# First forget-attention keys on unnormalised x, and a new order of operands, gates, values and gate sums

### What is the reference?

```python
x  = x + sqrelu_mlp(rmsnorm(x, norm_ff_g[0]), ff_w1[0], ff_w2[0])     # up0, down0
kv = rmsnorm(x, kv_norm_g) @ kvf_w          # keys k, values v, gate logits f (16 heads)
c  = cumsum(log_sigmoid(f + fgate_b))       # over the tokens: the gate sums
h  = rmsnorm(x, norm_mix_g[1])              # same root mean square, another gain
x  = x + fox_attention(h, fox_wq, fox_wo, k, v, c)
# rmsnorm(x, g) = x * rsqrt(mean(x*x) + eps) * g ; scores are q k / 8 + c_q - c_k, causal
```

### Which lines change?

The fox norm becomes an "early" one: while `down0` runs, `hA` is filled with x times the gain alone. `first_keys` multiplies it with the first key chunk, and VectorE scales the result by `rstd` at its eviction (`fk`, no low sum to add). `hB` now holds the normalised operand of gates and values, and `hA` is then filled again with that of the queries: the operands trade places, and there are three fillings in place of two. Gates and values of a pair come one after the other; the gate sums stand inside the query chunk, after its second pair. The dummy matmuls behind the norm go, the split of the first value chunk's low part moves ahead of the last tile of x, and ScalarE's split of the second key chunk (`split_hi(STAGE["foxk0"], RING, RING)`) moves behind the last query pair.

```diff
-EARLY = [("gu1", "ffa", 2), ("gu2", "ffb", 2)]
+EARLY = [("foxk0", "fox", 1), ("gu1", "ffa", 2), ("gu2", "ffb", 2)]
-... ("fox", 2), ...            # NORMS: fillings of operands
+... ("fox", 3), ...
-SINGLE = ["fox", "mixn"]
+SINGLE = ["mixn"]
+NEGC_AT = 1
 # TensorE
-            _, fox_gates = linear("foxf", hA, None, steps=True)
+            first_keys(0)
+            norm_sums("fox", sums_left["fox"])
+            for p in range(1, PAIRS):
+                first_keys(p)
+            _, fox_gates = linear("foxf", hB, pair_ready(nb + PAIRS), steps=True)
             for p in range(PAIRS):
-                fox_chunk("k0")(0, 0, pair=p)
                 fox_gates(0, 0, pair=p)
-            fox_chunk("v0")(0, 0)
-            pe.wait_ge(S("logf_ready"), 1)
-            ...
-            mm.then_inc(S("negc_made"), 1)
-            fox_chunk("q0")(0, 0)
+                fox_chunk("v0")(0, 0, pair=p)
+            for p in range(PAIRS):
+                fox_chunk("q0")(0, 0, pair=p)
+                if p == NEGC_AT:
+                    pe.wait_ge(S("logf_ready"), 1)
+                    ...
+                    mm.then_inc(S("negc_made"), 1)
 # ScalarE
-            residual("down0", "fox", [hA])
-            norm_hi("fox", hB, 1, pairs=[0, 1])
+            residual("down0", "fox", [hA, hB])
             ...
             linear("foxk0", split=False)
             linear("foxf", width=HEADS, split=False)
+            norm_hi("fox", hA, 2, pairs=[0])
+            log_sigmoid(small[:, 0, :], small[:, 1, :], small[:, 2, :], "fgate_z", 1)
+            norm_hi("fox", hA, 2, pairs=[1])
+            linear("foxv0", split=False)
+            norm_hi("fox", hA, 2, pairs=[2, 3])
             split_hi(STAGE["foxk0"], RING, RING)
-            norm_hi("fox", hB, 1, pairs=[2, 3])
-            log_sigmoid(small[:, 0, :], small[:, 1, :], small[:, 2, :], "fgate_z", 1)
-            linear("foxv0", split=False)
 # VectorE
+                    if name == "down0" and known == st.chunks - 1:
+                        split_lo(st, c + AHEAD, known + AHEAD)
+                        ahead = False
-            feed_forward("up0", "down0")
-            norm("fox", x, [(hA, lambda kt: col("kv", kt))])
+            feed_forward("up0", "down0", operand=("fox", hA, lambda kt: col("kv", kt)))
+            def first_keys():
+                st = STAGE["foxk0"]
+                wait("chunk_done", st.base + 1)
+                V.tensor_tensor(fk[:, 0:2, :], acc[:, st.acc_base % 2, :, 0:T], spread(rstd[:], 2),
+                                ALU.mult).then_inc(S("acc_summed"), 1)
+            norm_apply("fox", x, hB, lambda kt: col("kv", kt), 1, beside={2: first_keys})
             def fox_queries(pairs):
-                norm_apply("fox", x, hB, lambda kt: col("mix1", kt), 1, pairs=pairs)
+                norm_apply("fox", x, hA, lambda kt: col("mix1", kt), 2, pairs=pairs)
-            fox_queries([0, 1])
-            fox_chunk("k0", split=False)
+            split_lo(STAGE["foxk0"], AHEAD, AHEAD)
             linear("foxf", ...)
             ...
-            fox_queries([2, 3])
+            fox_queries([0, 1])
             wait("fgate_z_ln", 3)
             ...
-            split_lo(STAGE["foxk0"], AHEAD, AHEAD)
             fox_chunk("v0", split=False)
+            fox_queries([2, 3])
```

More of the change, by code:

```diff
@@ L53 @@
 NATIVE = ["pw1", "memk0", "memv0"]
-EARLY = [("gu1", "ffa", 2), ("gu2", "ffb", 2)]
+EARLY = [("foxk0", "fox", 1), ("gu1", "ffa", 2), ("gu2", "ffb", 2)]
 EARLY_NORMS = [norm for _, norm, _ in EARLY]
+SHIFTED = ["ffa", "ffb"]
 COLUMNS = [
@@ L155, in ring_of @@
     return s.ring + n - s.base
-NORMS = [("mix0", 0), ("mem", 0), ("memq0", 1), ("ff0", 1), ("fox", 2), ("memq1", 1),
+NORMS = [("mix0", 0), ("mem", 0), ("memq0", 1), ("ff0", 1), ("fox", 3), ("memq1", 1),
          ("ff1", 1), ("ffa", 2), ("mixn", 1), ("ffb", 2), ("final2", 0)]
@@ L166 @@
 TILED_NORMS = ["memq0", "ff0", "fox", "ff1", "ffa", "mixn", "ffb", "final2"]
-TILED_OPERANDS = ["memq0", "ff0", "ff1"] + EARLY_NORMS
+TILED_OPERANDS = ["memq0", "ff0", "fox", "ff1"] + SHIFTED
 FOLLOWS = {"pw2": "memq0", "memo0": "ff0", "down0": "fox", "foxo": "memq1", "memo1": "ff1", "down1": "ffa",
@@ L677, in early_linear @@
                 ready = pair_ready(at)
-                ready[0] = [(S("early_shift"), 2 * EARLY_NORMS.index(norm) + 2)] + ready[0]
+                ready[0] = [(S("early_shift"), 2 * SHIFTED.index(norm) + 2)] + ready[0]
                 for c in range(2):
@@ L1074, in _ @@
             nb = norm_base("fox")
-            def fox_chunk(name):
-                ready = pair_ready(nb) if name == "k0" else pair_ready(nb + PAIRS) if name == "q0" else None
-                return linear(f"fox{name}", hB if name[0] == "q" else hA, ready, steps=True)[1]
-            _, fox_gates = linear("foxf", hA, None, steps=True)
+            def first_keys(p):
+                st = STAGE["foxk0"]
+                slot, par = st.base % RING, st.acc_base % 2
+                ready = pair_ready(nb)
+                if p == 0:
+                    weights_ready(st, 0)
+                    acc_free(st, 0, 0)
+                for kt in (2 * p, 2 * p + 1):
+                    for sem, value in ready.get(kt, []):
+                        pe.wait_ge(sem, value)
+                    for j in range(2):
+                        at = kt * 2 * P + j * P
+                        mm = whole_tile(acc[:, par, j, 0:T], wsplit[:, slot, 0, at:at + P], wsplit[:, slot, 1, at:at + P],
+                                        hA[:, kt, :].rearrange("p (s t) -> p s t", s=2), kt == 0, kt == KT - 1)
+                if p == PAIRS - 1:
+                    mm.then_inc(S("chunk_done"), 1)
@@ L1081, in _ @@
+            def fox_chunk(name):
+                ready = pair_ready(nb + 2 * PAIRS) if name == "q0" else None
+                return linear(f"fox{name}", hA if name[0] == "q" else hB, ready, steps=True)[1]
+            first_keys(0)
[3 more added lines that the diff above has]
+            _, fox_gates = linear("foxf", hB, pair_ready(nb + PAIRS), steps=True)
             for p in range(PAIRS):
-                fox_chunk("k0")(0, 0, pair=p)
@@ new lines, in _ @@
+            for p in range(PAIRS):
+                fox_chunk("q0")(0, 0, pair=p)
+                if p == NEGC_AT:
+                    pe.wait_ge(S("logf_ready"), 1)
+                    pe.wait_ge(S("tri_loaded"), 16)
+                    for tt in range(TT):
+                        mm = nc.tensor.matmul(turned[0:HEADS, 0, :], small[:, 3, tt * HEADS:(tt + 1) * HEADS],
+                                              tri[:, tt, :], start=tt == 0, stop=tt == TT - 1)
+                    mm.then_inc(S("negc_made"), 1)
@@ L1507, in post @@
                         log_table(norm_name)
-                if early:
-                    at = EARLY_NORMS.index(norm_name)
+                if norm_name in SHIFTED:
                     nc.scalar.activation(dests[0][:, :, 0, 0:2], twice(mod[:, shift:shift + KT]), ACT.Copy).then_inc(S("early_shift"), 1)
@@ L2161, in before @@
                         last_tile(LAST, LAST, 0, bias or gain)
-                if norm_name in EARLY_NORMS:
-                    i = EARLY_NORMS.index(norm_name)
+                if norm_name in SHIFTED:
+                    i = SHIFTED.index(norm_name)
                     first = operand[1]
@@ L2320, in gated @@
                             t0, t1 = early_t[:, 0, :], early_t[:, 1, :]
-                        wait("early_shift_kept", 2 * [g for g, _, _ in EARLY].index(gu) + known + 1)
+                        wait("early_shift_kept", 2 * ["gu1", "gu2"].index(gu) + known + 1)
                         V.scalar_tensor_tensor(out=t0, in0=t0, scalar=early_s[:, known, 0:1], in1=aux[:, par, 0, :],
```

### What did one profiled run look like?

How to read it: one execution, slowest core, us unless ns; L and a number is a source line. 1 busy time by engine, 2 the same in 40 slices (tenths; PEclk the granted TensorE clock), 3 DMA queues, 4 the chain that set the end, 5 groups by cost and what they waited for, 6 DMA issues and landing times.

```text
span 1406.0 us, 22097 instructions
## 1 busy us (share of the span) xinstructions
PE 1382.0 (98%) x8617; PEld 1232.0 (88%) x8617; DVE 1108.8 (79%) x1613; ACT 738.0 (52%) x998; POOL 94.1 (7%) x69
## 2 busy tenths in 40 slices
PE   9999999999999999999999999999999999999997
PEld 7889997988899888888888998888988889988887
DVE  6995785888776887868887889997578678899664
ACT  3776754645334655645544365554454447566542
POOL 0681000000000000000000000000024100000000
PEclk9999999999999999999999999999999999999999
DMA  8446743455775556525567757758563535477451
GB/s 299 150 153 227 258 151 112 176 183 202 275 243 203 180 208 218 191 90 180 193 215 265 270 186 281 280 175 278 211 213 132 173 103 210 158 272 248 150 181 56
DMA packets 61017, 279.35 MB, mean 199 GB/s; under 512 B 6686, under 2 KB 8159, under 8 KB 36352
## 3 DMA queue, kind: packets, MB, share of 16 engines
q1 hardware_dynamic: 56968, 270.56, 54.8%
q10 hardware_dynamic: 3960, 7.58, 1.5%
HBM read 273.89 MB, written 4.19 MB: 198 GB/s over the span
## 4 chain that ended last, share of the span: by engine, by line
PE 84%; DVE 10%; DMA 3%; ACT 1%; issue 1%; SPq 0%; DVEq 0%; ACTq 0%
PE acc L562 34%; PE acc L564 18%; PE acc L588 8%; PE acc L639 4%; PE acc L640 4%; PE acc L641 4%; DVE wsplit L1978 3%; DMA ada_w<-in_ada 3%; PE acc L773 2%; DVE ada_w L2411 1%; PE acc L777 1%; PE stat L863 1%; PE stat L980 1%; PE score L1217 1%; PE score L942 1%
## 5 line engine op out<-in xcount | busy, mean ns | idle before, releaser
L1339 ACT ACTIVATE wsplit<-raw 128x2048 fp32r<-128x2048 f32 (+3 forms) x218 | 389.2, 1786 | 199.3 <-PE acc L564 138.4
L1978 DVE TENSOR_TENSOR wsplit<-raw,wsplit 128x2048 fp32r<-128x2048 f32 (+3 forms) x218 | 464.2, 2132 | 15.9 <-ACT wsplit L1339 15.7
L562 PE MATMUL acc<-hA,wsplit 128*128 128x512 f32 x1280 | 450.5, 394 | 2.3 <-DVE x L2068 0.9
L564 PE MATMUL acc<-hA,wsplit 128*128 128x256 f32 x1280 | 360.8, 282 | 0.0
L562 PEld LDWEIGHTS acc<-hA,wsplit 128*128 128x128 f32 x1280 | 240.3, 188 | 54.9 <-issue 4.0
L564 PEld LDWEIGHTS acc<-hA,wsplit 128*128 128x128 f32 x1280 | 241.9, 189 | 0.3
L562 PE MATMUL acc<-hid,wsplit 128*128 128x512 f32 x648 | 224.8, 390 | 0.0
L564 PE MATMUL acc<-hid,wsplit 128*128 128x256 f32 x648 | 182.7, 282 | 0.0
L1349 ACT ACTIVATE lowp<-acc 128x512 f32<-128x512 f32 (+1 forms) x114 | 66.8, 586 | 195.5 <-PE acc L564 167.2
L562 PEld LDWEIGHTS acc<-hid,wsplit 128*128 128x128 f32 x648 | 121.6, 188 | 25.5
L564 PEld LDWEIGHTS acc<-hid,wsplit 128*128 128x128 f32 x648 | 122.5, 189 | 0.0
(11 more groups left out here) (386 smaller groups left out, 2506.5 us busy)
## 6 DMA issues: line engine op xcount, KB each, us to landing
raw<-in_gu SPq DMA_DIRECT2D x44, 1024.0 KB, 4.9
ada_w<-in_ada SPq DMA_DIRECT2D x144, 256.0 KB, 4.7
raw<-in_up SPq DMA_DIRECT2D x32, 1024.0 KB, 4.8
raw<-in_down SPq DMA_DIRECT2D x32, 1024.0 KB, 4.9
raw<-in_dn SPq DMA_DIRECT2D x32, 704.0 KB, 4.1
raw<-in_pw SPq DMA_DIRECT2D x11, 1024.0 KB, 7.1
raw<-in_memk SPq DMA_DIRECT2D x8, 1024.0 KB, 4.9
raw<-in_memv SPq DMA_DIRECT2D x8, 1024.0 KB, 6.2
```

The costliest lines, as they stand in the source:

```text
L562: nc.tensor.matmul(dst.rearrange("p (s t) -> p s t", s=2), w, h, start=start, stop=False, skip_group_check=True)
L564: return nc.tensor.matmul(dst[:, 0:T], lo_w, h[:, 0, :], start=False, stop=stop, skip_group_check=True)
L1339: nc.scalar.activation(wsplit[:, slot, 0, 0:elems_of(n)], raw[:, slot, 0:elems_of(n)], ACT.Copy).then_inc(S("w_hi"), 1)
L1978: V.tensor_tensor(wsplit[:, slot, 1, 0:e], raw[:, slot, 0:e], wsplit[:, slot, 0, 0:e].bitcast(F32), ALU.subtract).then_inc(S("w_lo"), 1)
```

### What were the times without the change?

| what | value |
|---|---|
| median of 3 runs | 1408.08 us |
| the profiled execution: its own time, span of its profile | 1407.86 us, 1406.0 us |
| TensorE busy in the span | 1382.0 us (98%) |
| VectorE busy, ScalarE busy | 1108.8 us (79%), 738.0 us (52%) |
| 40 dummy matmuls (`keep_clock`, L883) behind the squares of x | 4.53 us from 441.19 us on |
| stretch 448.10 to 455.90: TensorE busy, VectorE busy, granted clock | 7.06, 5.05 of 7.80 us, 1.00 |
| stretch 455.90 to 471.60: TensorE busy, VectorE busy, granted clock | 15.70, 14.35 of 15.70 us, 1.00 |
| stretch 471.60 to 548.00: TensorE busy, VectorE busy, granted clock | 75.60, 65.64 of 76.40 us, 1.00 |

### What happened to the run time?

About level: a run takes 0.36% more time than it did.

| | before | after |
|---|---|---|
| median of 6 runs each | 1407.84 us (1406.95 to 1409.06) | 1413.12 us (1409.74 to 1416.12) |
| ratio after to before, 95% interval | | 1.0036 [1.0021, 1.0051] |
| the profiled execution: its own time, span | 1407.86, 1406.0 us | 1409.74, 1407.9 us |
| TensorE, VectorE, ScalarE busy | 1382.0, 1108.8, 738.0 us | 1377.3, 1114.9, 739.4 us |

What follows compares the result with a forecast made beforehand. VectorE was to set the pace from the norm on. The query sum moves from 470.15 to about 472.1; with about 0.9 us of TensorE slack that gives +1.0 us, 1409.1 us, range 1405.3 to 1412.6.

Steps and rivals of the forecast that it cites:

- the fall of the clock: TensorE waits twice for nearly 2 us around the query pairs without dummies; clock falls there, 1413 us; slower 0.22.
- the price of 4 us: At a fallen clock the query chunk and half of k1 take twice as long, some 4 us net of waits.
- the 0.9 us of slack: TensorE before the first scores: about 0.9 us of slack against the later query sum; behind them all is full.
- The chain of VectorE and ScalarE ahead of the scores: Gates' bias to negc cast 8.2 us: query pass 6.2, value eviction 0.7, copy waits 1.3; query sum about 472.1.
- ScalarE's split, which was to hold the transfers: Split of foxk1, 1.9 us, directly ahead of the negc transfers: they begin near 465.4 instead of 463.57.
- the norm's start: Norm waits for the root, behind the first key pair; rstd still ends near 444.1, VectorE's pass starts at 444.10.

### Why was the prediction wrong?

The forecast was 1409.1 us, no change, in a range up to 1412.6; the kernel took 1413.12 us, and 1412.04 when it was run again.

**The main cause is TensorE's granted clock, which the forecast's sum left out.** The change drops 40 dummy matmuls that kept TensorE busy while the norm was computed, and opens six waits of 0.7 to 1.5 us. In its executions the mean granted clock then lies between 0.994 and 0.999, and the time runs from 1416.12 us at 0.994 to 1409.74 at 0.999. With dummies put into the six waits, and nothing else moved, every clock is 0.998 or 0.999 and the time falls from 1412.04 to 1409.5 us on the same chip. The kernel before without its 40 dummies, otherwise unchanged, takes 1413.6 us for 1407.8, and its trace shows 17 us at half clock. A trace of the changed kernel with dummies at two of the six waits holds a fall of 3.4 us: there the way from the norm's root (the last step of `rstd`) to the sum of the first query chunk takes 29.14 us instead of 27.66. So the clock makes about 2.5 us of the 4.2 us that the changed kernel lost on that chip. Whole stretches stand at full clock (1.00, 2.4 GHz) or at half (0.50, 1.2 GHz); a mean between them, as 0.66, is of a stretch that holds both. The Trainium skill, "TensorE: Matmul & The Clock Gate", Part 1, says of the gate that "the default state is throttled, and activity releases the throttle", and its table of states gives these two levels; the traces here agree.

**The step that failed: the sum counted the dummies as mere filling.** The prediction did name the fall of the clock as the strongest way to a slower kernel, at 1413 us, but gave it a chance of 0.22 and kept it out of the likeliest case. That the time came out at just 1413.12 us is luck in part: the price of 4 us was worked out for other waits than those where the fall was seen, and the measured loss holds further parts, told below. The profile before had the sign: 4.5 us of dummies at the place where TensorE had nothing to do, and a clock of 1.00 in every stretch behind them; the sum had to ask what the clock does without them. It also placed the fall at the wrong waits. It expected it around the query pairs; with dummies at those two waits alone the time was 1412.63 us and the clock 0.993 to 0.998, with dummies at the other four alone 1409.55 us and 0.998 or 0.999 (before on that chip: 1408.6). A trace of the former shows half clock right behind the waits of 0.67 and 1.09 us around the first gates, for 3.4 us.

**The second step that failed: the 0.9 us of slack were not there.** The forecast had the sum of the first query chunk 1.95 us later (near 472.1 us) and took off about 0.9 us of slack that TensorE was to have before the first scores, which left +1.0 us. In the quickest execution, at full clock, that sum came at 472.19 us, 2.0 later, and the first scores moved as far, from 471.72 to 473.74 us; the time grew by 1.9 us. TensorE's first instruction for the scores began 0.27 us behind the end of that sum already in the kernel before (471.11 for 470.84), and begins 0.26 us behind it after the change; the first scores themselves follow 0.88 and 0.86 us behind it. So the 0.9 us stand in the path both times, and nothing could be taken off.

**The chain of VectorE and ScalarE ahead of the scores was right in its main step, and came out at the right time by luck.** Forecast: gates' bias at 456.3, cast of the gate sums (negc) near 464.5, their transfers near 465.4. The quickest execution showed 457.06, 465.18 and 465.62. From bias to cast it took 8.12 us where 8.2 were forecast. But ScalarE's split, which was to hold the transfers for about 0.9 us, didn't: they begin 0.03 us behind the end of the cast, as before the change. What made up for it is the norm's start, 0.9 us later than forecast. That the order of work costs time was right too. With dummies in the waits and the first two query pairs moved ahead of VectorE's wait for the gates (3.07 us idle) the cast came at 462.97, the query sum at 469.98, and the kernel took 1407.5 us against 1409.5 with dummies alone: 2.0 us for the order in the medians, 1.7 in the traces. Clock (2.5) and order (2.0) together cover the whole loss of 4.2 us: with both mended the kernel stands 0.3 us under the one before, a ratio of 0.9998 with the interval [0.9988, 1.0009].

**The norm's start was undersized.** It was to stay at 444.1 us and came at 445.0 in the quickest execution. In that profile VectorE waited 3.4 us for a transfer of the modulation weights (1.8 before), its split of the first value chunk (moved ahead of the last tile of x) ran until 441.0, and the last tile, whose matmuls ended at 440.2, waited for it. In another execution the split was over in time and the norm started 0.4 us earlier; so this part varies (444.29 to 445.62 over the six traces of the changed kernel with and without dummies and with the new order) and was not tested by itself.

**What the first key chunk ahead of the norm brought: nothing by itself.** TensorE finished its first value chunk at 458.1, 3.7 us earlier than before (461.8), and then waited for VectorE. Even with both losses mended the gain doesn't show: the first scores wait for the query sum, which comes 26.0 us behind the norm's root then, and came 26.5 us behind it before.

Open: there is no trace of the unedited changed kernel with a fallen clock; where it falls there rests on one trace of the nearly equal kernel with dummies at the query pairs. Not all of the spread is the clock's: two executions, one of the changed kernel and one of it with dummies in four waits, took 1415.5 and 1416.7 us at a clock of 0.998, and two more 1412.4 and 1412.2 us; what held them is not known.

### What carries over to other kernels?

Before you take filler matmuls away or move work into their place, ask what TensorE does in every gap that is left, and price a fallen clock there: one run without the filler tells it. When the times of a kernel spread more than those of the kernel before, look at the granted clock of every execution before you read one trace, since the profiled one may be the one that was spared. Moving TensorE's work forward pays only if the engine that ends the wait behind it (here VectorE, through transfers and ScalarE) gets shorter too.

### What did the runs show of the hardware?

Two waits of 0.67 and 1.09 us, with eight matmuls of 32 or 16 columns between them, were followed in one trace by 3.4 us at half clock, and in both profiles of the unedited changed kernel (clock 0.999) the same waits were followed by no fall (1.00 in every stretch from 440 to 480 us): by these traces the program alone doesn't decide it. One wait of 4.29 us was followed by 17 us at half clock, although TensorE was busy from 445.8 us on with waits of at most 0.6 us; the clock came back near 461.7. The Trainium skill, "TensorE: Matmul & The Clock Gate", Part 1, also tells that one kernel's slow start varies from run to run; no run here tests its start. What varies here is the mean clock of whole executions: 0.993 to 0.998 over seven of one kernel.
